# Attention runs of a two-block transformer kernel: order of a pair's weighted values, transpositions and spread reciprocals on TensorE

## The diff under test

It touches TensorE's stream in the four undifferenced kinds (moba, dil, axial, na; the last two run twice), in all six runs.
Order of step t on TensorE, before: even: scores of t and t+1, [spread reciprocals], parts(t), transposition of t-2, values of the pair t-4, t-3; odd: [spread reciprocals], parts(t), transposition of t-2.
After: even: scores of t and t+1, values of the pair t-4, t-3, [spread reciprocals], parts(t), transposition of t-2; odd: transposition of t-2, parts(t).
The spread reciprocals move from steps 15, 23, 27, 35 to 16, 24, 28, 34; other engines take theirs one to four steps behind, by the same table. The parts in FILL stay; in the last group of na one part moves from step 35 to step 24. Parts in steps t mod 8 = 0 to 7 are 3, 3, 2, 2, 3, 3, 0, 0 (moba, dil, na) and 3, 3, 2, 0, 0, 0, 0, 0 (axial, which has a q_turn in step 5 mod 8), for three groups; the last group's are moba and axial 2, 2, 2, 1, 1, 0, 0, 2, 2, 2, 2, dil 1, 0, 0, 0, 1, 0, 0, 0, 1, 1, 1.

```diff
-Y_TURN = {"moba": (15, 23, 27, 35), "diff": (20, 28, 33, 41)}
-Y_TURN["axial"] = (15, 23, 27, 35)
+Y_TURN = {"moba": (16, 24, 28, 34), "diff": (20, 28, 33, 41)}
+Y_TURN["axial"] = Y_TURN["moba"]
...
+                def turned(tt):
+                    if tt < 2:
+                        pe.wait_ge(v_copied, 4 * b["v"] - 1 + tt)
+                    pe.wait_ge(p_ready, u + tt + 3)
+                    pe.wait_ge(pt_copied, u + tt + 1)
+                    transposed(tt, span(tt)).then_inc(pt_ready, 1)
+
+                def pair_values(tv):
+                    if tv == 1:
+                        pe.wait_ge(y_split, 2 * b["g"] + 1)
+                    if tv % 8 == 1:
+                        pe.wait_ge(o_taken, u + 8 * max(tv // 8 - 1, 0) + 2)
+                    pe.wait_ge(pt_copied, u + tv + 3)
+                    weighted_pair(OB[tv // 8 % 2], tv // 2 % 4, span(tv), lambda head, k: values(tv // 8, 64 * head, k))
+
                 for t in range(end + 1):
                     if t < 32 and t % 2 == 0:
                         score(t); score(t + 1)
-                    late = kind == "axial" and t in turns[0:2]
-                    if t in turns and not late:
-                        (y_turn if kind == "diff" else den_turn)(b, turns.index(t), kind)
+                    if kind != "diff":
+                        if t % 2 == 0 and 0 <= t - 3 < 32:
+                            pair_values(t - 3)
+                        if t in turns:
+                            den_turn(b, turns.index(t), kind == "axial")
+                        if t % 2 and 0 <= t - 2 < 32:
+                            turned(t - 2)
+                    elif t in turns:
+                        y_turn(b, turns.index(t))
                     if kind == "axial" and t < 24 and t % 8 == TURN["sum"]:
                         q_turn(axial_turn(b, t // 8 + 1))
                     for part in parts[sum(slots[:t]):sum(slots[:t + 1])]:
...
-                        continue
-                    tt = t - 2
-                    if 0 <= tt < 32:
-                        if tt < 2:
-                            pe.wait_ge(v_copied, 4 * b["v"] - 1 + tt)
-                        pe.wait_ge(p_ready, u + tt + 3)
-                        pe.wait_ge(pt_copied, u + tt + 1)
-                        transposed(tt, span(tt)).then_inc(pt_ready, 1)
-                    if late:
-                        den_turn(b, turns.index(t), kind)
-                    tv = t - 3
-                    if 0 <= tv < 32:
-                        if tv == 0:
-                            pe.wait_ge(y_split, 2 * b["g"] + 1)
-                        g, head = tv // 8, tv % 2
-                        if head:
-                            if tv % 8 == 1:
-                                pe.wait_ge(o_taken, u + 8 * max(g - 1, 0) + 2)
-                            pe.wait_ge(pt_copied, u + tv + 3)
-                            weighted_pair(OB[g % 2], tv // 2 % 4, span(tv), lambda head, k: values(g, 64 * head, k))
+                    elif t % 2 == 0 and 0 <= t - 2 < 32:
+                        turned(t - 2)
...
-                attention(H("na", l), H("na_q0", l), "na", first_gate, [1] * 12)
+                attention(H("na", l), H("na_q0", l), "na", first_gate, [2] + [1] * 10)
```

More of the change, by code:

```diff
@@ L729, in weighted_pair, with den_turn @@
                             last.then_inc(o_ready, 1)
-            def den_turn(b, g, kind):
+            def den_turn(b, g, axial):
                 pe.wait_ge(den_ready, b["dr"] + 4 * g + 4)
-                if g < 3 and kind == "axial":
+                if g < 3 and axial:
                     pe.wait_ge(pb_taken, b["b"] + 2 + min(g + 2, 3) + 1)
@@ L745, in den_turn, with y_turn @@
                 last.then_inc(yt_ready, 2)
-            def y_turn(b, g, kind):
+            def y_turn(b, g):
                 pe.wait_ge(y_normed, b["df"] + g + 1)
```

## The program it belongs to

```python
s = jnp.einsum('bhqd,bhkd->bhqk', q, k) * scale + bias      # masked where not allowed
p = jax.nn.softmax(s, axis=-1)
o = jnp.einsum('bhqk,bhkd->bhqd', p, v)
```

## Baseline

| | |
|---|---|
| median of 3 runs | 3070.02 us (3066.81 to 3074.24) |
| profiled execution | 3071.7 us |
| PE busy (matmuls) | 3000.4 us, 98% |
| DVE / ACT / POOL busy | 1356.1 / 795.1 / 1657.0 us |
| share of the ending chain that is PE | 72% |
| granted PE clock | 1.00 in all stretches of attention looked at but 620 to 760 us, with 0.98 |
| first axial run, 1334 to 1425 us | PE busy 89.86 of 91.00 us, ACT busy 58.75 us |
| one part behind scores, to the transposition's start | 0.80 us (1409.58 to 1410.38) |
| two parts behind scores, to the transposition's start | 1.50 us (1403.27 to 1404.77) |
| idle ahead of a weight load of L726 | 15.3 us for issue, 12.8 us for the copy L1251, in all runs |

### One profiled run, no edit

How to read it: one execution, slowest core, us unless ns; L and a number is a source line. 1 busy time by engine, 2 the same in 40 slices (tenths; PEclk the granted TensorE clock), 3 DMA queues, 4 the chain that set the end, 5 groups by cost and what they waited for, 6 DMA issues and landing times.

```text
span 3071.7 us, 44245 instructions
## 1 busy us (share of the span) xinstructions
PE 3000.4 (98%) x14668; PEld 2368.5 (77%) x14668; DVE 1356.1 (44%) x2331; ACT 795.1 (26%) x1455; POOL 1657.0 (54%) x1254
## 2 busy tenths in 40 slices
PE   8998999999999999999999999999999999999998
PEld 6766888886678888777688878888767788778886
DVE  3254544223445442244434476640543344576622
ACT  3343222112432220154421132210263411222201
POOL 4334666664156666533356646676424366556674
PEclk9998999999999999999999999999999999999999
DMA  6252233322122233212322222332213222222232
GB/s 159 78 165 82 95 97 100 109 93 86 32 69 96 96 106 103 97 42 76 83 74 101 86 76 96 96 106 101 69 39 98 64 97 92 82 82 96 96 113 79
DMA packets 99747, 276.64 MB, mean 90 GB/s; under 512 B 38014, under 2 KB 38782, under 8 KB 99634
## 3 DMA queue, kind: packets, MB, share of 16 engines
q1 hardware_dynamic: 97184, 269.03, 27.6%
q10 hardware_dynamic: 2450, 6.13, 0.9%
HBM read 271.39 MB, written 11.54 MB: 92 GB/s over the span
## 4 chain that ended last, share of the span: by engine, by line
PE 72%; DVE 2%; issue 1%; ACT 1%; DVEq 0%; ACTq 0%
PE PA L485 11%; PE PA L487 11%; PE PA L486 11%; PE PB L485 9%; PE PB L487 9%; PE PB L486 9%; PE O L726 2%; PE S L680 2%; PE T L591 2%; DVE hl L1484 1%; DVE tmps L1523 1%; PE O L517 1%; PE PB L743 0%; PE O L524 0%; ACT probs L1245 0%
## 5 line engine op out<-in xcount | busy, mean ns | idle before, releaser
L467 POOL TENSOR_TENSOR wl<-raw,wh 128x1024 fp32r<-128x1024 f32 (+2 forms) x416 | 1125.4, 2705 | 33.4
L464 POOL TENSOR_TENSOR zero<-zero 128x1 f32<-128x1 f32 x416 | 82.5, 198 | 1350.1 <-PE PA L487 611.2
L485 PE MATMUL PA<-hh,wh 128*128 128x512 f32 x1328 | 536.8, 404 | 12.8 <-DVE hl L1484 12.8
L487 PE MATMUL PA<-hh,wl 128*128 128x512 f32 x1328 | 519.2, 391 | 0.0
L486 PE MATMUL PA<-hl,wh 128*128 128x512 f32 x1328 | 519.0, 391 | 0.0
L465 POOL CAST wh<-raw 128x1024 fp32r<-128x1024 f32 (+2 forms) x416 | 475.1, 1142 | 0.0
L485 PE MATMUL PB<-hh,wh 128*128 128x512 f32 x896 | 357.2, 399 | 1.2 <-DVE tmps L1869 1.2
L487 PE MATMUL PB<-hh,wl 128*128 128x512 f32 x896 | 349.4, 390 | 0.0
L486 PE MATMUL PB<-hl,wh 128*128 128x512 f32 x896 | 349.1, 390 | 0.0
L485 PEld LDWEIGHTS PA<-hh,wh 128*128 128x128 f32 x1328 | 250.2, 188 | 117.8 <-issue 45.2
L487 PEld LDWEIGHTS PA<-hh,wl 128*128 128x128 f32 x1328 | 250.2, 188 | 53.3
(11 more groups left out here) (331 smaller groups left out, 4767.0 us busy)
## 6 DMA issues: line engine op xcount, KB each, us to landing
raw<-in_w_up SPq DMA_DIRECT2D x176, 512.0 KB, 3.4
raw<-in_w_down SPq DMA_DIRECT2D x64, 768.0 KB, 4.3
raw<-in_w_merge SPq DMA_DIRECT2D x48, 768.0 KB, 4.3
raw<-in_w_out SPq DMA_DIRECT2D x32, 512.0 KB, 3.4
strips_na<-in_rpb SPq DMA_DIRECT2D x1, 7620.0 KB, 32.1
raw<-in_w_pool SPq DMA_DIRECT2D x12, 512.0 KB, 3.4
raw<-in_w_na_qk SPq DMA_DIRECT2D x12, 512.0 KB, 3.5
raw<-in_w_na_v SPq DMA_DIRECT2D x8, 512.0 KB, 3.4
```

Of the source, the lines that this page charges most:

```text
L464: nc.gpsimd.tensor_tensor(zero[:, :], zero[:, :], zero[:, :], ALU.add)
L467: nc.gpsimd.tensor_tensor(wl[s][:, 0:width], raw[s][:, 0:width], wh[s][:, 0:width].bitcast(F), ALU.subtract).then_inc(w_split, 1)
L485: mm(dst, h_, rh, start=first, stop=False)
L487: return mm(dst, l_, rh, start=False, stop=last)
```

## Timing with the edit

Slower: a run takes 1.5% more time than it did.

| | before | after |
|---|---|---|
| median | 3068.41 us (3066.81 to 3074.24, 4 runs) | 3111.73 us (3111.2 to 3122.34, 4 runs) |
| profiled span | 3071.7 us | 3109.8 us |
| PE busy | 3000.4 us, 98% | 2998.7 us, 96% |
| ratio | | 1.0146, 95% interval 1.0134 to 1.0158 |

The kernel became slower by 43 us. TensorE's busy time is the same; it stands still more. The first fence is TensorE's list of waits in the kernel before, the second the same list of the kernel after (us in total, times, longest us); L726 and L729 are the same line, the weighted values.

A forecast was written before the change was run, and what follows sets the result against it. The prediction took TensorE to bound the attention runs: 42 us of new waits less 16 us of saved shape changes made +26 us, so 3096 us, 8 in 10 between 3068 and 3114 us.

The forecast's parts named there:

- One change of shape less for each pair saves 16 us: On TensorE, three instead of four shape changes per pair of units, 0.17 us each over 96 pairs: 16 us saved.
- The chain on ScalarE is 3.2 us, the wait about 1.2 us where no parts stand: From the transpositions' start, exponential, copy, exponential, copy take about 3.2 us before values; without parts TensorE waits about 1.2 us.
- Some 32 waits, nearer 1.8 us in the causal runs, and none before, 42 us: TensorE's waits ahead of values: 18 at steps 8, 16, 24, 6 axial, some 8 in last groups; previously hidden; 42 us.
- I take nothing for axial's square root with its table loads: In axial's ScalarE chain, square root and table loads add nothing extra, since part of the predicted waits will overlap others.
- ScalarE runs ahead, the waits vanish and only the saving remains, 3054 us: Earlier transpositions let ScalarE run ahead, waits mostly vanish, 16 us saved remain: 3054 us; chance of faster 0.13.

## Afterwards

### Why the prediction was right, and where its sum was off

**Main cause.** The change made the kernel 43 us slower (3068.4 to 3111.7 us) because TensorE's weighted values now wait for ScalarE. Behind the two transpositions ScalarE still made exponential, copy, exponential, copy. The values need the second copy, 3.29 us behind the start of the transpositions (1490.02 to 1493.31 us in the trace after). Where no parts stand in the odd step, TensorE has only 2 transpositions and the scores, about 2.1 us, in between. TensorE's idle time for that copy rose from 4.9 us in 12 waits to 46.6 us in 44. That this is the cause is shown by a run with the change kept whole on TensorE and only ScalarE's order turned to copy, copy, exponential, exponential: 3054.9 us (the kernel before took 3071.25 us beside it), and 0.6 us of that wait left. With only the values put back behind the even step's parts the kernel took 3083.8 us and waited 15.5 us for the copy.

**"One change of shape less for each pair saves 16 us": confirmed pair by pair; that the total agrees is partly luck.** Step pairs with the copy covered got shorter by 0.14 to 0.22 us (neighbourhood run: 7.50 to 7.28, 6.15 to 5.93), which over 96 pairs is 13 to 21 us. With ScalarE's order turned, the whole kernel ended 16 us below the one before, but that figure is made of several things. From each run's first scores to the first work behind the run, its profile is 15.1 us shorter in the six runs together. Of these, 4.3 us are waits for the copy that the kernel before still had (4.9 less 0.6 us). So TensorE's new order, with the moved reciprocals in it, is worth about 11 us (an estimate). The two profiled spans differ by 19.0 us. Most of the rest arises in and behind the differential run, which the change doesn't touch: the granted clock was 0.50 there for 20.5 us before and for 6.8 us in this kernel. The Trainium skill, TensorEngine Tiling (Array Packing), section Key Properties, says that changing the tiling mode, and not just the tile, drains the engine. The trace agrees: in the kernel before, the weight load behind the values stood idle for 0.17 us. Going from the scores (64 rows of the array) straight to the values (64 columns) seems to cost about as much: from the start of four score matmuls of 512 columns to the values took 1.06 us, while 16 matmuls of 128 columns, the same 2048 columns in all, took 0.86 us behind others of their own shape. That makes 0.2 us, an estimate.

**"The chain on ScalarE is 3.2 us, the wait about 1.2 us where no parts stand": confirmed.** 3.29 us and, in the neighbourhood runs, 1.21 us more between the starts of scores and values than the covered 1.06 us.

**"Some 32 waits, nearer 1.8 us in the causal runs, and none before, 42 us": the sum agrees, its terms don't.** There were 44 waits. The 20 in the last groups, where 8 were taken, held 17.4 us instead of 9.6: one part in the odd step (0.70 us) covers only a piece, and the neighbourhood and dilated runs have one or none there. In the causal runs at steps 8, 16 and 24 values started 1.6 us late, but 0.56 us of that is the second score waiting for VectorE, which stays when ScalarE's order is turned, so only about 1.05 us belongs to the copy; these six waits held 5.9 us instead of 10.8. In all TensorE stood idle for the copy for 46.6 us, and the kernel before, taken to hide it, had already stood idle for 4.9 us. That the rise of 41.7 us meets the predicted 42 is luck: the errors cancel.

**"I take nothing for axial's square root with its table loads": this term was not nothing.** A table load stands in that chain. The timeline of the first axial run after, steps 6 to 8:

```profile
1361.66 1.09 PE L591 MATMUL T<-ident,probs 128*128 128x128 f32 x8
1362.40 1.28 ACT L1248 ACT_TABLE_LOAD   x1 [0.78 <-PE T L591]
...
1363.70 0.72 ACT L1248 ACTIVATE probs<-biased,stats 128x512 f32<-128x512 f32 x1
1364.42 0.57 ACT L1254 ACTIVATE probsT<-T 128x512 f32<-128x512 f32 x1
...
1364.89 0.71 ACT L1248 ACTIVATE probs<-biased,stats 128x512 f32<-128x512 f32 x1
1365.60 0.58 ACT L1254 ACTIVATE probsT<-T 128x512 f32<-128x512 f32 x1
...
1366.23 1.09 PE L729 MATMUL O<-probsT,tmps 128*64 128x128 f32 x16 [1.55 <-ACT probsT L1254]
```

The load of the exponential's table (1.28 us) waits for the first transposition like the exponential itself, so values start 4.57 us behind the transpositions. There are six such waits, with 1.6 us each put down to the copy instead of 1.2, so some 2 us more, which are part of the 46.6.

**What the sum didn't have: the clock.** The forecast was +42 us of waits less 16 us saved, +26 us. The two profiled spans differ by 38 us, all of it in the six runs. Part of the rest is TensorE's clock. The first fence is the kernel before, the dilated run and the first axial run; the second is the kernel after, the same two runs and two stretches in them (stretch, length, then for each engine busy us and instructions, PEclk, DMA share, GB/s).

```profile
718.00:806.00 88.00, 83.73 (x535) 58.45 (x537) 28.71 (x130) 36.92 (x105) 22.32 (x22) 0.96 0.19 55
1334.00:1425.00 91.00, 89.86 (x655) 61.38 (x656) 40.73 (x107) 58.75 (x120) 21.79 (x26) 1.00 0.13 39
```
```profile
719.00:813.00 94.00, 85.36 (x521) 61.12 (x523) 26.74 (x128) 35.02 (x105) 20.64 (x19) 0.91 0.17 51
1344.00:1445.00 101.00, 89.58 (x651) 61.98 (x651) 39.85 (x106) 57.52 (x121) 20.66 (x24) 0.98 0.12 35
742.60:746.00 3.40, 3.40 (x10) 2.57 (x9) 0.00 (x0) 0.00 (x0) 0.00 (x0) 0.51 0.65 200
1415.00:1418.20 3.20, 3.20 (x26) 2.78 (x23) 0.00 (x0) 0.00 (x0) 0.00 (x0) 0.50 0.00 0
```

Behind a wait of 1.0 us (dilated run) and one of 1.6 us (axial run) the granted clock fell to 0.5, the lower of the two levels (1.2 GHz), for a few microseconds. Matmuls of 512 columns then followed each other by 0.43 instead of 0.23 us. There were four such stretches in the six runs that the kernel before doesn't have. Two of them have a twin at full clock, and there they cost 1.5 and 1.6 us: step pair 8 of the dilated run took 9.63 us, where the causal run before it, with the same parts, took 8.09; step pair 24 of the first axial run took 10.61 and that of the second, at full clock, 9.01. At that price the four make some 6 us (an estimate). The other part is the saving, which with the moved reciprocals was 11 us and not 16. The sum is then 42 less 11, with 6 for the clock: 37 of the 38 us.

That the waits brought the clock down is argued, not tried by itself. For it speak the order in time, the clock's staying at 1.00 in the axial and neighbourhood runs once the waits were gone, and the mean granted clock of whole executions: 0.988 to 0.991 in the four of the kernel after, 0.994 to 0.996 in fourteen of the kernel before. Against a simple link speaks that with the values put back behind the parts, 14 waits of up to 1.9 us brought no such stretch (only the one at the start of the dilated run, which every kernel here has), and that every kernel has some outside the six runs.

**The rival, "ScalarE runs ahead, the waits vanish and only the saving remains, 3054 us", failed as long as ScalarE kept its order.** An exponential may not start until its probs buffer has been transposed, so it can't run ahead. The forecast of 3096 us, range 3068 to 3114, held the 3111.7 us near its top. The direction and the mechanism were right; the size was short by the clock (about 6 us) and by a saving taken some 5 us too high.

### What to carry to other kernels

Moving work on the engine that bounds the kernel also shortens the cover of another engine's in-order chain. Before two producers are put side by side, write down what the other engine does between them and the consumer, and turn its order with them: here the same TensorE stream was worth +43 us with ScalarE's old order and -16 us with the new one. Then add up the waits of the kernel before as well, and compare terms and not only totals: a sum of 42 us met a measured 41.7 here although its largest terms were off by up to 8 us. Look for the steps with the least filling; the average over the run (ScalarE 25% busy) says nothing on them.

### What the hardware showed unexpectedly

A short wait can cost more than itself. TensorE was 91% busy over the dilated run after (85.36 of 94.00 us), with waits of 0.7 to 2.6 us, and its granted clock still fell to half there three times more than before; where a twin at full clock can be compared, a fall cost about 1.6 us on top of the wait. Waits of the same size in the neighbourhood runs (1.11 us, clock 1.00 over 103 us) and in the second axial run brought no fall, and what decides is left open.

The clock also falls elsewhere, and not always at the same place. In the kernel before with only the reciprocals moved it was at half from 2221.7 to 2228.3 us, in work that the kernel before does at full clock, and 3.3 us were lost there. Two profiles should be compared stretch by stretch before a few us between them are put down to a change.
